# The first expert layer's gather of the tokens x split in two: eight experts in front of the first pass, eight behind the second round

## The chip, the cores and the metric

The kernel runs on one core of a Trainium2 chip. The metric is the device time of one execution in microseconds (us). Before the change it is 2921.58 us, the median of three runs from 2919.12 to 2923.42.

## The reference

Two transformer blocks over 256 tokens x and, in the second block, 256 context tokens. Each of the second block's two layers ends in an expert layer. Each of its 16 experts takes the 32 tokens of each sequence with the highest affinity for it. In the first layer this is done for x and for the context.

```python
def expert_choice_ffn(h, w_router, w1, w3, w2):
    B, T, _ = h.shape
    cap = (EC_CAPACITY_FACTOR * T) // N_EXPERTS          # 32
    aff = jax.nn.softmax((h @ w_router).astype(jnp.float32), axis=-1)
    gate, idx = lax.top_k(jnp.swapaxes(aff, 1, 2), cap)
    bidx = jnp.arange(B)[:, None, None]
    xe = h[bidx, idx]
    hid = jax.nn.silu(jnp.einsum('becd,edf->becf', xe, w1)) * jnp.einsum('becd,edf->becf', xe, w3)
    ye = jnp.einsum('becf,efd->becd', hid, w2) * gate[..., None].astype(h.dtype)
    return jnp.zeros_like(h).at[bidx, idx].add(ye)
...
# in second_block, layer l
x = x + g2 * expert_choice_ffn(h2, moe_router[l], moe_w1[l], moe_w3[l], moe_w2[l])
if need_ctx:
    xc = xc + g2c * expert_choice_ffn(hc2, moe_router[l], moe_w1[l], moe_w3[l], moe_w2[l])
```

## The kernel before

Everything is float32. In the first expert layer (`moe(0)`) a pass works on two experts with 64 tokens each, 32 of the context (s=1) and 32 of x (s=0), so there are eight passes. One pass needs 24 weight chunks of 1 MB, which SyncE's queue loads into a ring of 12 slots; a slot is loaded again once TensorE has used it. Six chunks of the first pass (`EARLY`) go to other places in front of it. Tokens are gathered by products of the token rows `TM` with one-hot columns `PM`: for x, 8 pairs of products of 512 columns for all 16 experts, which VectorE and ScalarE copy to `XE`, with the columns of the first two experts going to `XCUR` as well. The one-hots need x's top 32 of each expert, found by VectorE just before. After the first pass's two up-projections, a loop of 7 rounds does the down-projection of one pass, the up-projections of the next, and the scatter of the first, whose sums VectorE adds up in `MACC`.

Of the kernel before, what the change touches and what calls it, by code (L numbers as in the profile page):

```python
# [164 lines left out]
def two_blocks(nc, T, out):  # L165

    with ExitStack() as ctx:
# [221 lines left out]
        XE = area(0, KT, 2 * NE * CAP)  # L389
        TM = area(8192, 4, D)  # L390
        MACC = [area(8192, KT, 2 * S), area(0, KT, S)]
# [6 lines left out]
        IREP, GREP, IC, GC = area(14152, P), area(14280, P), area(14408, NE), area(14424, NE)  # L398
# [82 lines left out]

        EARLY = [{6: "sx", 7: "hot_c", 12: 10240, 13: "h0", 14: "h1", 15: 8192},
# [4 lines left out]
        def early_row(place, row):  # L489

            if place == "xc":
                return XC[:, 4 * row:4 * row + 4, S:2 * S]
            if place == "hot_c":
                return (flat(PM[:, 2:4, :]), HIDT)[row]
            if place == "sx":
                return SX[:, D * row:D * (row + 1)]
            if place in ("h0", "h1"):
                at = 4 * int(place[1]) + 2 * row
                return flat(H[:, at:at + 2, :])  # L500
            return AR[:, place + D * row:place + D * (row + 1)]

        def early_half(place, row, half):

            v = early_row(place, row)
            return v[:, 2 * half:2 * half + 2, :] if place == "xc" else v[:, 512 * half:512 * half + 512]
# [6 lines left out]
        def xe_view(s, k):  # L513

            return XE[:, k, :].rearrange("p (e s c) -> p e s c", s=2, c=CAP)[:, :, s, :]
# [8 lines left out]
        def _(pe):  # L524
# [394 lines left out]
            def block2_pe():  # L919
# [411 lines left out]

                def gather_pass(name, hot):

                    for half in range(2):
                        b = tiles[f"{name}{half}"][0]
                        for j in range(4):
                            for t in range(2):
                                mm(bank[b][:, j * P:(j + 1) * P], TM[:, t, paired(4 * half + j)], hot(t),
                                   j == 0 and t == 0, t == 1, full[b] if j == 3 and t == 1 else None)  # L1340
# [8 lines left out]
                def moe(l):  # L1349
# [12 lines left out]
                    if l == 0:  # L1362
                        gather_all(1, 5, KT, (4, 5, 6, 7))
                        index_rows(0, 0, 0)
                        gather_all(0, 0, KT, range(8))
                    else:
                        index_rows(1, 0, 0, 0, P)
                        emptied(pe, "ib1.0")
                        for t in range(2):
                            for g in range(2):  # L1370
                                emptied(pe, f"tm1.{t}{g}")
                        for half in range(2):
                            fill(f"m1.p.x{half}", 4 + half)
                        gather_pass("m1.p.x", lambda t: PM[:, t, 0:P])
                        index_rows(1, 0, 7, P, 512)
                    slot_rows(l, 6)
# [47 lines left out]
                    def scatter(i):  # L1424

                        emptied(pe, f"m{l}.ya", i)
                        emptied(pe, f"m{l}.yb", i)
                        pe.wait_ge(pg_ready, before + 1 + i)
                        for k in range(KT):
                            b = fill(f"m{l}.f{k}", k % 4, i, STEP[k % 4])  # L1430
                            mm(bank[b][:, 0:nt], YS[:, k * P:(k + 1) * P], PG[:, 0:nt], True, True, full[b])

                    def up(pre, i):

                        if l == 1:
                            emptied(pe, f"{pre}x0", i)
                            emptied(pe, f"{pre}x1", i)
                        elif i is None:
                            for k in range(KT):
                                emptied(pe, f"xe0.0{k}")  # L1440
                            pe.wait_ge(sig("xcur_c"), 1)
                        else:
                            pe.wait_ge(xcur_ready, 1 + i)
                        by_weights(f"{pre}h1", 0, XCUR, i)
                        by_weights(f"{pre}h3", 2, XCUR, i)
# [4 lines left out]
                    with pe.Fori(0, passes - 1) as i:  # L1450
                        loads.loop(i, groups)
                        if l == 1:
                            for half in range(2):
                                fill(f"m1.x{half}", 4 + half, i, STEP[4 + half])
                            pe.wait_ge(sig("picked"), 1 + i)
                            gather_pass("m1.x", lambda t: PMC[:, t * P:(t + 1) * P])
                        else:
                            for b in (4, 5):
                                pe.wait_ge(free[b], takes[b] + STEP[b] * i)
                        by_weights(f"m{l}.y", 6, HIDT, i)  # L1460
                        up(f"m{l}.", i)
                        scatter(i)
                        turn_hidden(f"m{l}.", i)
                    loads.end(passes - 1)
                    for b in range(8):
                        fills[b] += STEP[b] * (passes - 2)
                        takes[b] += STEP[b] * (passes - 2)
                    emptied(pe, f"m{l}.t0", passes - 2)
                    emptied(pe, f"m{l}.t1", passes - 2)
# [47 lines left out]
        def _(dve):  # L1517
# [351 lines left out]
            def block2_dve():  # L1869
# [302 lines left out]
                def one_hots(l, s, c0=0, c1=512):  # L2172

                    b = filled(dve, f"ib{l}.{s}" if c0 == 0 else f"ib{l}.rest")
                    for t in range(2):
                        ins = ts(PM[:, 2 * s + t, c0:c1], bank[b][:, c0:c1], const("iota_p")[:, t:t + 1], ALU.is_equal)
                    ins.then_inc(free[b], 1)

                def gathered(s, k):

                    b = filled(dve, f"xe0.{s}{k}")
                    v = bank[b][:, :].rearrange("p (e c) -> p e c", c=CAP)
                    if s == 0:
                        dve.tensor_copy(xcur_view(0)[:, k], v[:, 0:2, :])
                    dve.tensor_copy(xe_view(s, k), v).then_inc(free[b], 1)

                def moe(l):
# [25 lines left out]
                    one_hots(l, 0, *((0, 512) if l == 0 else (0, P)))  # L2213
                    if l == 0:
                        for k in range(1, KT, 2):
                            gathered(0, k)
                    else:
                        take("m1.p.x1", XCUR[:, 4 * P:8 * P], lambda b: b[:, :])
                        one_hots(1, 0, P, 512)
# [10 lines left out]
                    def pick(n):  # L2230

                        if l == 0:
                            dve.tensor_copy(XCUR.rearrange("p (k c) -> p k c", c=P),
                                            XE[:, :, bass.ds(n * P, P)]).then_inc(xcur_ready, 1)
# [20 lines left out]
                    def accumulate(i):  # L2256
                        for k in range(KT):
                            b = filled(dve, f"m{l}.f{k}", i)
                            tt(MACC[l][:, k, :], MACC[l][:, k, :], bank[b][:, 0:nt], ALU.add).then_inc(free[b], 1)
# [5 lines left out]
                    with dve.Fori(0, passes - 1) as i:  # L2265
                        pick(i + 1)
# [3 lines left out]
                        gated_hidden(f"m{l}.", i)  # L2270
                        accumulate(i)
                        turned_hidden(f"m{l}.", i)
                        one_hot(i + 1)
                    emptied(dve, f"m{l}.f7", passes - 2)
# [37 lines left out]
        def _(act):  # L2312
# [222 lines left out]
            def block2_act():  # L2535
# [151 lines left out]
                def gathered(s, k):  # L2687
# [3 lines left out]
                    if s == 0:  # L2691
                        f(xcur_view(0)[:, k], v[:, 0:2, :], ACT.Copy)
                    f(xe_view(s, k), v, ACT.Copy).then_inc(free[b], 1)

# [47 lines left out]
                def moe(l):  # L2742
# [13 lines left out]
                    if l == 0:  # L2756
                        for k in range(5, KT):
                            gathered(1, k)
                        for k in range(KT):
                            emptied(act, f"xe0.1{k}")  # L2760
                        f(xcur_view(1), XE[:, :, 0:P].rearrange("p k (e s c) -> p k e s c", s=2, c=CAP)[:, :, :, 1, :],
                          ACT.Copy).then_inc(sig("xcur_c"), 1)
                        for k in range(0, KT, 2):
                            gathered(0, k)
# [19 lines left out]
                    with act.Fori(0, PASSES[l] - 1) as i:  # L2784
# [73 lines left out]
        def _(sp):  # L2858
# [72 lines left out]
            def block2_sp():  # L2931
# [3 lines left out]
                def moe(l):  # L2935
                    groups, passes = experts(l)[2], PASSES[l]

                    def load_early(n, w):
# [7 lines left out]
                        elif place == 8192:  # L2946
                            filled(sp, "xe0.07")
# [8 lines left out]
                        for row in range(2):  # L2956
                            o = early_row(place, row)
                            v = w[:, row, :].rearrange("p (a b) -> p a b", b=S) if place == "xc" else w[:, row, :]
# [21 lines left out]
                    with sp.Fori(0, passes - 1) as i:  # L2980
                        loads.loop(i, groups)
                        one_pass(i + 1)
                    loads.end(passes - 1)
# [81 lines left out]
```

## Time and profile before

| | before |
|---|---|
| time, median of 3 | 2921.58 us |
| time of the profiled execution | 2920.33 us |
| its span in the profile | 2918.1 us |
| TensorE busy (matmul) | 2617.6 us, 90% |
| VectorE busy | 620.2 us, 21% |
| ScalarE busy | 443.2 us, 15% |
| granted TensorE clock, mean | 0.961 |
| HBM read | 695.30 MB, 240 GB/s over the span |
| chain that ended last | TensorE 73%, DMA 21%, VectorE 4% |
| `ring<-moe_w` loads | 368 of 1024 KB |

```text
span 2918.1 us, 29910 instructions
## 1 busy us (share of the span) xinstructions
PE 2617.6 (90%) x12443; PEld 1817.5 (62%) x12443; DVE 620.2 (21%) x1319; ACT 443.2 (15%) x765; POOL 43.8 (2%) x55
## 2 busy tenths in 40 slices
PE   8999899999999999999999999888889988656656
PEld 7887688888888878888876553333334755212212
DVE  2011321013102231113134641111113153000002
ACT  1001310013002320003223520000002132000001
POOL 0000000000000011000000100000000000000000
PEclk9999999999999999999999999999999999788887
DMA  9447584465447477444422147999998216999997
GB/s 305 151 152 238 180 275 150 153 202 188 146 156 245 152 245 181 152 144 151 144 89 85 58 148 318 422 422 422 422 422 293 102 44 240 422 421 422 422 422 303
DMA packets 277469, 700.85 MB, mean 240 GB/s; under 512 B 16696, under 2 KB 199144, under 8 KB 230184
## 3 DMA queue, kind: packets, MB, share of 16 engines
q1 hardware_dynamic: 270320, 686.99, 63.8%
q10 hardware_dynamic: 4944, 8.07, 0.9%
q0 software_dynamic: 2112, 4.46, 0.8%
q8 instruction: 70, 1.15, 0.2%
q14 instruction: 23, 0.19, 0.0%
HBM read 695.30 MB, written 4.06 MB: 240 GB/s over the span
## 4 chain that ended last, share of the span: by engine, by line
PE 73%; DMA 21%; DVE 4%; issue 1%; SPq 1%; ACT 1%; ACTq 0%; DVEq 0%
PE bank L530 71%; DMA ring<-moe_w 20%; PE bank L539 2%; SPq L2867 1%; DVE AR L1527 0%; DVE AR L1530 0%; DVE AR L1539 0%; ACT AR L2316 0%; DVE H L1530 0%; DVE XC L1533 0%; DMA cst<-const 0%; DVE AR L1533 0%; DVE AR L1920 0%; DMA AR<-vec 0%; ACT L2316 0%
## 5 line engine op out<-in xcount | busy, mean ns | idle before, releaser
L530 PE MATMUL bank<-H,ring 128*128 128x256 f32 (+1 forms) x5120 | 1149.6, 385 | 20.0 <-ACT H L2316 8.1
L530 PEld LDWEIGHTS bank<-H,ring 128*128 128x128 f32 (+1 forms) x5120 | 968.9, 190 | 188.8 <-issue 46.7
L530 PE MATMUL bank<-ring,AR 128*64 128x512 f32 (+1 forms) x2960 | 576.8, 697 | 214.0 <-DMA ring<-moe_w 203.1
L530 PEld LDWEIGHTS bank<-ring,AR 128*64 128x64 f32 (+1 forms) x2960 | 189.6, 139 | 582.8 <-issue 567.0
L530 PE MATMUL bank<-AR,ring 128*128 128x256 f32 (+2 forms) x1504 | 333.2, 380 | 5.1 <-DVE AR L1539 5.1
L530 PE MATMUL bank<-AR 128*64 128x256 f32 (+14 forms) x1152 | 308.6, 441 | 19.1 <-DVE AR L2237 6.2
L530 PEld LDWEIGHTS bank<-AR,ring 128*128 128x128 f32 (+2 forms) x1504 | 283.7, 189 | 47.7 <-DVE AR L1539 5.6
L2316 ACT ACTIVATE AR<-bank 128x512 f32<-128x512 f32 (+3 forms) x199 | 115.9, 586 | 1233.3 <-PE bank L530 828.9
L1527 DVE TENSOR_TENSOR AR<-bank,AR 128x512 f32<-128x512 f32 (+2 forms) x105 | 72.3, 689 | 831.6 <-PE bank L530 789.9
L530 PEld LDWEIGHTS bank<-AR 128*128 128x128 f32 (+7 forms) x1152 | 162.4, 185 | 124.7 <-issue 91.9
L2316 ACT ACTIVATE AR<-AR 128x512 f32<-128x512 f32 (+6 forms) x157 | 97.3, 644 | 869.3 <-DVE AR L1527 788.1
L1527 DVE TENSOR_TENSOR AR<-AR,bank 128x512 f32<-128x512 f32 (+1 forms) x112 | 70.4, 630 | 734.3 <-PE bank L530 733.8
L530 PE MATMUL bank<-ring,H 128*128 128x256 f32 (+1 forms) x960 | 172.0, 473 | 0.0
L530 PEld LDWEIGHTS bank<-ring,H 128*128 128x128 f32 (+1 forms) x960 | 120.4, 159 | 43.6 <-issue 29.1
L2316 ACT ACT_TABLE_LOAD x80 | 102.6, 1283 | 13.2 <-DVE AR L1533 5.4
L1527 DVE TENSOR_TENSOR AR<-AR 128x512 f32<-128x512 f32 (+7 forms) x118 | 83.7, 715 | 68.9 <-ACT AR L2316 62.1
L539 PEld LDWEIGHTS bank<-cst,AR 128*128 128x128 f32 (+2 forms) x379 | 45.9, 161 | 65.6 <-issue 34.7
L539 PE MATMUL bank<-cst,AR 128*128 128x128 f32 (+2 forms) x379 | 62.7, 292 | 23.9 <-DMA AR<-vec 9.1
L2316 ACT ACTIVATE AR<-XC 128x512 f32<-128x512 f32 (+1 forms) x84 | 43.7, 544 | 213.1 <-DVE XC L1533 135.2
L1539 DVE COPY AR<-bank 128x512 f32<-128x512 f32 (+3 forms) x52 | 31.9, 630 | 193.7 <-PE bank L530 163.5
L530 PE MATMUL bank<-AR,cst 128*128 128x256 f32 (+3 forms) x174 | 55.7, 446 | 11.9 <-DVE AR L1527 9.6
L1530 DVE TENSOR_SCALAR AR<-AR 128x1 f32<-128x1 f32 (+4 forms) x170 | 49.5, 298 | 31.5 <-ACT AR L2316 26.2
(116 smaller groups left out, 578.1 us busy)
## 6 DMA issues: line engine op xcount, KB each, us to landing
ring<-moe_w SPq DMA_DIRECT2D x368, 1024.0 KB, 16.0
ring<-ffn_w SPq DMA_DIRECT2D x132, 1024.0 KB, 5.3
ring<-ada_w SPq DMA_DIRECT2D x48, 1024.0 KB, 5.2
ring<-m_w_in SPq DMA_DIRECT2D x26, 1024.0 KB, 10.0
ring<-even_w_in SPq DMA_DIRECT2D x24, 1024.0 KB, 5.1
AR<-moe_w SPq DMA_DIRECT2D x18, 512.0 KB, 6.7
ring<-m_w_out SPq DMA_DIRECT2D x8, 1024.0 KB, 9.1
ring<-ple_gate SPq DMA_DIRECT2D x8, 1024.0 KB, 5.1
```

The source lines that it names most:

```text
L530: ins = pe.matmul(o, lhsT, rhs, start=start, stop=stop, skip_group_check=True)
L539: ins = pe.transpose(o, src, ident[0:n, 0:n])
L1527: return dve.tensor_tensor(o, a, b, op)
L1530: return dve.tensor_scalar(o, a, s1, s2, op0, op1) if s2 is not None else dve.tensor_scalar(o, a, s1, None, op0)
L1539: dve.tensor_copy(o, v).then_inc(free[b], 1)
L2316: return act.activation(o, i, func, **kw)
L2867: sp.dma_start(v, src).then_inc(w_in[s], 16)
```

## The change

For x, the one-hot columns of experts 0 to 7 alone (256 of 512) are made in front of the first pass, and 8 pairs of products of 256 columns gather them, two pairs to a bank; each copy to `XCUR` now comes before the copy to `XE` and is what the first pass waits for. The other 256 one-hot columns go to a buffer `PMB`, and their gather stands behind the second round, for which the first two rounds are taken out of the loop, on all engines. `XE` is laid out by sequence first. `TM` of x has to live on until then, so the sum `MACC` moves to `H`, and the early chunk 15 moves from `TM`'s place to the half of `XE` that is not filled yet; its load waits for the context's gather instead of for x's.

```diff
-        XE = area(0, KT, 2 * NE * CAP)
+
+        XE = area(0, 2, KT, NE * CAP)
         TM = area(8192, 4, D)
-        MACC = [area(8192, KT, 2 * S), area(0, KT, S)]
+        MACC = [H[:, :, :], area(0, KT, S)]
         P1, P3 = [area(14464, D), area(10240, D)], [area(15488, D), area(11264, D)]
         PMC = area(14152, S)
         LG, AF, LMX = area(12288, 4, NE), area(12352, 4, NE), area(12416, 8)
         AFT, TV, TI, TIF = area(12424, 512), area(12936, 2, CAP), area(13000, 2, CAP), area(13064, 2, CAP)
         LGT = AFT
         BD = [area(13128 + 512 * (1 - s), 512) for s in range(2)]
-        IREP, GREP, IC, GC = area(14152, P), area(14280, P), area(14408, NE), area(14424, NE)
+        IREP, GREP, IC, GC = area(13128, P), area(13256, P), area(12288, NE), area(12304, NE)
+        PMB = area(13952, 2, S)
...
+        PEELED = [("a", "b"), ()]
+
+
+
+        EARLY = [{6: "sx", 7: "hot_c", 12: 10240, 13: "h0", 14: "h1", 15: "xe"},
                  {6: "sx", 7: 6144, 8: "hot_c", 9: 10240, 10: "xc", 15: 0, 16: 2048, 17: 4096, 19: "h0", 20: "h1"}]
 
         ISSUED = [(*range(7), 8, 9, 10, 11, 16, 17, 13, 14, 7, 12, 15), ()]
...
+            if place == "xe":
+                return XE[:, 0, 4 * row:4 * row + 4, S:2 * S]
...
+                def gather_x(half, banks):
+
+
+                    for j in range(4):
+                        b = fill(f"xh{half}.{j}", banks[j])
+                        for n in range(2):
+                            for t in range(2):
+                                mm(bank[b][:, n * S:(n + 1) * S], TM[:, t, paired(2 * j + n)],
+                                   PMB[:, t, :] if half else PM[:, t, 0:S], n == 0 and t == 0, t == 1,
+                                   full[b] if n == 1 and t == 1 else None)
...
                         gather_all(1, 5, KT, (4, 5, 6, 7))
-                        index_rows(0, 0, 0)
-                        gather_all(0, 0, KT, range(8))
+                        index_rows(0, 0, 0, 0, S)
+                        emptied(pe, "ib0.0")
+                        for t in range(2):
+                            for g in range(2):
+                                emptied(pe, f"tm0.{t}{g}")
+                        gather_x(0, (4, 5, 6, 7))
+                        index_rows(0, 0, 3, S, 512)
                     else:
                         index_rows(1, 0, 0, 0, P)
                         emptied(pe, "ib1.0")
@@ -1373,7 +1396,7 @@
                             fill(f"m1.p.x{half}", 4 + half)
                         gather_pass("m1.p.x", lambda t: PM[:, t, 0:P])
                         index_rows(1, 0, 7, P, 512)
-                    slot_rows(l, 6)
+                    slot_rows(l, (2, 6)[l])
...
-                        elif i is None:
-                            for k in range(KT):
-                                emptied(pe, f"xe0.0{k}")
-                            pe.wait_ge(sig("xcur_c"), 1)
+                        elif n is None:
+                            pe.wait_ge(sig("xcur_first"), 5)
                         else:
-                            pe.wait_ge(xcur_ready, 1 + i)
+                            pe.wait_ge(xcur_ready, 1 + n)
...
-                    with pe.Fori(0, passes - 1) as i:
-                        loads.loop(i, groups)
+                    def one_round(pre, i, n):
+
                         if l == 1:
                             for half in range(2):
                                 fill(f"m1.x{half}", 4 + half, i, STEP[4 + half])
-                            pe.wait_ge(sig("picked"), 1 + i)
+                            pe.wait_ge(sig("picked"), 1 + n)
                             gather_pass("m1.x", lambda t: PMC[:, t * P:(t + 1) * P])
                         else:
                             for b in (4, 5):
-                                pe.wait_ge(free[b], takes[b] + STEP[b] * i)
-                        by_weights(f"m{l}.y", 6, HIDT, i)
-                        up(f"m{l}.", i)
-                        scatter(i)
-                        turn_hidden(f"m{l}.", i)
-                    loads.end(passes - 1)
+                                pe.wait_ge(free[b], takes[b] if i is None else takes[b] + STEP[b] * i)
+                        by_weights(f"{pre}y", 6, HIDT, i)
+                        up(pre, i, n)
+                        scatter(pre, i, n)
+                        turn_hidden(pre, i)
+
+                    for n, name in enumerate(PEELED[l]):
+                        one_round(f"m{l}.{name}.", None, n)
+                    if l == 0:
+                        emptied(pe, "ib0.rest")
+                        gather_x(1, (0, 1, 2, 3))
+                    peeled = len(PEELED[l])
+                    rounds = passes - 1 - peeled
+                    with pe.Fori(0, rounds) as i:
+                        loads.loop(i, groups)
+                        one_round(f"m{l}.", i, i + peeled)
...
+                def gathered_x(j):
+
+                    b = filled(dve, f"xh0.{j}")
+                    v, pair = halves(b), slice(2 * j, 2 * j + 2)
+                    dve.tensor_copy(xcur_view(0)[:, pair], v[:, :, 0:64].rearrange("p k (e c) -> p k e c", c=CAP)).then_inc(sig("xcur_first"), 1)
+                    dve.tensor_copy(XE[:, 0, pair, 0:S], v).then_inc(free[b], 1)
...
-                    one_hots(l, 0, *((0, 512) if l == 0 else (0, P)))
+                    one_hots(l, 0, 0, (S, P)[l])
                     if l == 0:
-                        for k in range(1, KT, 2):
-                            gathered(0, k)
+                        gathered_x(1)
+                        gathered_x(3)
+                        one_hots(0, 0, S, 512)
...
-                            dve.tensor_copy(XCUR.rearrange("p (k c) -> p k c", c=P),
-                                            XE[:, :, bass.ds(n * P, P)]).then_inc(xcur_ready, 1)
+                            for s in range(2):
+                                ins = dve.tensor_copy(xcur_view(s), XE[:, s, :, bass.ds(n * 64, 64)]
+                                                      .rearrange("p k (e c) -> p k e c", c=CAP))
+                            ins.then_inc(xcur_ready, 1)
...
+                    if l == 0:
+                        emptied(dve, "xh0.0")
+                        emptied(dve, "xh0.2")
+                    for n, name in enumerate(PEELED[l]):
+                        one_round(f"m{l}.{name}.", None, n)
+                    if l == 0:
+                        for j in range(4):
+                            b = filled(dve, f"xh1.{j}")
+                            dve.tensor_copy(XE[:, 0, 2 * j:2 * j + 2, S:2 * S], halves(b)).then_inc(free[b], 1)
+                    peeled = len(PEELED[l])
+                    rounds = passes - 1 - peeled
+                    with dve.Fori(0, rounds) as i:
+                        one_round(f"m{l}.", i, i + peeled)
...
+                def gathered_x(j):
+
+                    b = filled(act, f"xh0.{j}")
+                    v, pair = halves(b), slice(2 * j, 2 * j + 2)
+                    f(xcur_view(0)[:, pair], v[:, :, 0:64].rearrange("p k (e c) -> p k e c", c=CAP),
+                      ACT.Copy).then_inc(sig("xcur_first"), 1)
+                    f(XE[:, 0, pair, 0:S], v, ACT.Copy).then_inc(free[b], 1)
...
-                        f(xcur_view(1), XE[:, :, 0:P].rearrange("p k (e s c) -> p k e s c", s=2, c=CAP)[:, :, :, 1, :],
-                          ACT.Copy).then_inc(sig("xcur_c"), 1)
-                        for k in range(0, KT, 2):
-                            gathered(0, k)
+                        f(xcur_view(1), XE[:, 1, :, 0:64].rearrange("p k (e c) -> p k e c", c=CAP),
+                          ACT.Copy).then_inc(sig("xcur_first"), 1)
+                        gathered_x(0)
+                        gathered_x(2)
...
-                        elif place == 8192:
-                            filled(sp, "xe0.07")
```

## Rows read from the trace of the kernel before

**Rows 1.** Timeline of TensorE around the gather of x: start, length, instructions, idle before.

```profile
1740.01 1.12 PE L530 MATMUL bank<-AR,cst 16*128 16x512 f32 x2 [2.20 <-DVE AR L1527]
1742.72 15.40 PE L530 MATMUL bank<-AR 128*128 128x512 f32 x32 [1.60 <-DVE AR L1530]
...
1759.66 10.52 PE L530 MATMUL bank<-ring,AR 128*64 128x512 f32 x48 [1.00 <-DVE AR L2224]
```

**Rows 2.** Busy time by window: length, PE, PEld, DVE, ACT, POOL, TensorE clock, DMA share, GB/s.

```profile
1742.00:1746.00 4.00, 3.28 (x5) 1.52 (x6) 0.58 (x1) 0.00 (x0) 0.00 (x0) 0.57 0.96 350
...
1750.00:1754.00 4.00, 4.00 (x10) 1.77 (x10) 0.82 (x2) 1.00 (x3) 0.00 (x0) 1.00 0.00 0
...
1790.00:1794.00 4.00, 3.87 (x18) 1.61 (x20) 3.48 (x2) 0.00 (x0) 0.00 (x0) 1.00 0.18 74
```

**Rows 3.** Timeline of TensorE in the second and third round.

```profile
1868.28 3.66 PE L530 MATMUL bank<-ring,AR 128*64 128x512 f32 x16 [1.32 <-DMA ring<-moe_w]
...
1891.73 7.13 PE L530 MATMUL bank<-AR 128*128 128x512 f32 x16
```

More of the change, by code:

```diff
@@ L480, in two_blocks @@
         PASSES_BEFORE = [0, PASSES[0]]
-        EARLY = [{6: "sx", 7: "hot_c", 12: 10240, 13: "h0", 14: "h1", 15: 8192},
+        PEELED = [("a", "b"), ()]
+        EARLY = [{6: "sx", 7: "hot_c", 12: 10240, 13: "h0", 14: "h1", 15: "xe"},
                  {6: "sx", 7: 6144, 8: "hot_c", 9: 10240, 10: "xc", 15: 0, 16: 2048, 17: 4096, 19: "h0", 20: "h1"}]
@@ L505, in early_half @@
             v = early_row(place, row)
-            return v[:, 2 * half:2 * half + 2, :] if place == "xc" else v[:, 512 * half:512 * half + 512]
+            return v[:, 2 * half:2 * half + 2, :] if place in ("xc", "xe") else v[:, 512 * half:512 * half + 512]
         def paired(k):
@@ L513, in xe_view @@
         def xe_view(s, k):
-            return XE[:, k, :].rearrange("p (e s c) -> p e s c", s=2, c=CAP)[:, :, s, :]
+            return XE[:, s, k, :].rearrange("p (e c) -> p e c", c=CAP)
         def xcur_view(s):
@@ L1422, in turn_hidden, with scatter, up @@
                                 turn(bank[b][:, j * P:(j + 1) * P], P3[l][:, paired(f)], full[b] if j == 3 else None)
[L1424 to L1428, printed above, removed]
+                    def scatter(pre, i, n):
+                        emptied(pe, f"{pre}ya", i)
+                        emptied(pe, f"{pre}yb", i)
+                        pe.wait_ge(pg_ready, before + 1 + n)
                         for k in range(KT):
-                            b = fill(f"m{l}.f{k}", k % 4, i, STEP[k % 4])
+                            b = fill(f"{pre}f{k}", k % 4, i, STEP[k % 4])
                             mm(bank[b][:, 0:nt], YS[:, k * P:(k + 1) * P], PG[:, 0:nt], True, True, full[b])
-                    def up(pre, i):
+                    def up(pre, i, n=None):
                         if l == 1:
@@ L1458, in moe @@
                             for b in (4, 5):
-                                pe.wait_ge(free[b], takes[b] + STEP[b] * i)
-                        by_weights(f"m{l}.y", 6, HIDT, i)
-                        up(f"m{l}.", i)
-                        scatter(i)
-                        turn_hidden(f"m{l}.", i)
-                    loads.end(passes - 1)
+                                pe.wait_ge(free[b], takes[b] if i is None else takes[b] + STEP[b] * i)
[13 more added lines that the diff above has]
+                        one_round(f"m{l}.", i, i + peeled)
+                    loads.end(rounds)
                     for b in range(8):
[L1466 to L1469, printed above, removed]
+                        fills[b] += STEP[b] * (rounds - 1)
+                        takes[b] += STEP[b] * (rounds - 1)
+                    emptied(pe, f"m{l}.t0", rounds - 1)
+                    emptied(pe, f"m{l}.t1", rounds - 1)
                     by_weights(f"m{l}.z.y", 6, HIDT, None)
@@ L2175, in one_hots @@
                     for t in range(2):
-                        ins = ts(PM[:, 2 * s + t, c0:c1], bank[b][:, c0:c1], const("iota_p")[:, t:t + 1], ALU.is_equal)
+                        hot = PMB[:, t, :] if l == 0 and c0 else PM[:, 2 * s + t, c0:c1]
+                        ins = ts(hot, bank[b][:, c0:c1], const("iota_p")[:, t:t + 1], ALU.is_equal)
                     ins.then_inc(free[b], 1)
@@ L2182, in gathered @@
                     v = bank[b][:, :].rearrange("p (e c) -> p e c", c=CAP)
-                    if s == 0:
-                        dve.tensor_copy(xcur_view(0)[:, k], v[:, 0:2, :])
                     dve.tensor_copy(xe_view(s, k), v).then_inc(free[b], 1)
+                def gathered_x(j):
[3 more added lines that the diff above has]
+                    dve.tensor_copy(XE[:, 0, pair, 0:S], v).then_inc(free[b], 1)
                 def moe(l):
@@ L2254, in turned_hidden, with accumulate @@
                         dve.tensor_copy(HIDT[:, 512:1024], bank[b][:, :]).then_inc(free[b], 1)
-                    def accumulate(i):
+                    def accumulate(pre, i):
                         for k in range(KT):
-                            b = filled(dve, f"m{l}.f{k}", i)
+                            b = filled(dve, f"{pre}f{k}", i)
                             tt(MACC[l][:, k, :], MACC[l][:, k, :], bank[b][:, 0:nt], ALU.add).then_inc(free[b], 1)
@@ L2264, in moe, with one_round @@
                     one_hot(0)
-                    with dve.Fori(0, passes - 1) as i:
-                        pick(i + 1)
+                    def one_round(pre, i, n):
+                        pick(n + 1)
                         if l == 1:
@@ L2269, in moe @@
                             dve.tensor_copy(XCUR[:, 4 * P:8 * P], bank[b][:, :]).then_inc(free[b], 1)
[L2270 to L2274, printed above, removed]
+                        gated_hidden(pre, i)
+                        accumulate(pre, i)
+                        turned_hidden(pre, i)
+                        one_hot(n + 1)
+                    if l == 0:
[11 more added lines that the diff above has]
+                        one_round(f"m{l}.", i, i + peeled)
+                    emptied(dve, f"m{l}.f7", rounds - 1)
                     for k in range(KT):
@@ L2690, in gathered @@
                     v = bank[b][:, :].rearrange("p (e c) -> p e c", c=CAP)
-                    if s == 0:
-                        f(xcur_view(0)[:, k], v[:, 0:2, :], ACT.Copy)
                     f(xe_view(s, k), v, ACT.Copy).then_inc(free[b], 1)
+                def gathered_x(j):
[4 more added lines that the diff above has]
+                    f(XE[:, 0, pair, 0:S], v, ACT.Copy).then_inc(free[b], 1)
                 def odd():
@@ L2783, in moe @@
                     turned(f"m{l}.p.", None)
-                    with act.Fori(0, PASSES[l] - 1) as i:
+                    for name in PEELED[l]:
+                        rows(f"m{l}.{name}.", None)
+                        gate(f"m{l}.{name}.", None)
+                        turned(f"m{l}.{name}.", None)
+                    with act.Fori(0, PASSES[l] - 1 - len(PEELED[l])) as i:
                         if l == 1:
@@ L2957, in load_early @@
                             o = early_row(place, row)
-                            v = w[:, row, :].rearrange("p (a b) -> p a b", b=S) if place == "xc" else w[:, row, :]
+                            v = w[:, row, :].rearrange("p (a b) -> p a b", b=S) if place in ("xc", "xe") else w[:, row, :]
                             sp.dma_start(o, v).then_inc(sig(f"early{list(EARLY[l]).index(n)}"), 16)
@@ L2979, in moe @@
                     first_pass()
-                    with sp.Fori(0, passes - 1) as i:
+                    peeled = len(PEELED[l])
+                    for n in range(peeled):
+                        for w, q, g in parts():
+                            load(w[(n + 1) * groups + g, q], 2, D)
+                    with sp.Fori(0, passes - 1 - peeled) as i:
                         loads.loop(i, groups)
-                        one_pass(i + 1)
-                    loads.end(passes - 1)
+                        one_pass(i + 1 + peeled)
+                    loads.end(passes - 1 - peeled)
                 for s in (1, 0):
```

## The prediction

> Before the first pass TensorE bounds this stage: it gathers x for 15.40 us with nothing beside it [rows 1], and in 1750-1754 us the DMA share is 0.00 [rows 2], since the ring is full and its slots come free only when the first pass uses them. Later the weights bound it: TensorE waits 1.32 us for a load before each 3.66 us of products [rows 3]. So an earlier first pass starts the slots coming free earlier, and the saturated stream, with all that follows, moves with it.
>
> What leaves the path: the gather is halved. Of its 32 records, 5 fell into the first 3.28 us at the clock of 0.57, and the other 27 took 12.1 us, 0.45 each [rows 1, 2]. At half width the slow stretch does 10, and 22 at 0.22 us take 4.9, together 8.2 us: 7.2 saved. The index product of 1.12 us and the one-hots behind it, 1.60 us, are halved too, about 1.0 together. The tail, in which TensorE waited 1.00 us for VectorE's copies [rows 1], loses some 0.4, as the copy to XCUR comes first. Sum: 8.6 us.
>
> What is added: 8 us of gather behind the second round. There the ring has 12 slots, some 30 us of stream at the 2.5 us per chunk that 3.66 + 1.32 us for two chunks gives. Without new slots the stream must bridge the scatter's 7.13 us, the turns and the gather, some 20 us, so it should not pause; TensorE makes the time up from its waits, about 8 us in a round [rows 3]. The early chunk 15 arrives sooner, but the stream pauses with a full ring anyway (share 0.18 at 1790 us [rows 2]), so that brings nothing. The sum's move to H and the split copies are off the path.
>
> The strongest way to slower: straight-line code of the two peeled rounds is fetched behind saturated weight loads and TensorE stalls beyond its slack, or the second gather stops the stream; 15 us of that would end at about 2928 us.
>
> I forecast 2913.0 us, range 2909.5 to 2917.5; chances: faster by over 0.2% 0.86, within 0.2% 0.10, slower 0.04.

## The result and the profile after

| | before | after |
|---|---|---|
| time, median of 8 runs | 2922.34 us | 2912.07 us |
| lowest to highest | 2919.12 to 2924.42 | 2909.74 to 2913.89 |
| ratio, 95% interval | | 0.9964, 0.9954 to 0.9974 |
| time of the profiled execution | 2920.33 us | 2909.74 us |
| its span | 2918.1 us | 2907.6 us |
| first product of the first pass | 1759.66 us | 1748.81 us |

The change makes the kernel 10.3 us faster by the medians; the interval allows 7.6 to 13.4 us. 2913.0 was forecast.

In the fences of the changed kernel, L537 is the helper that stood at L530, and L1559, L1562 and L2372 are those that stood at L1527, L1530 and L2316. In its variants they shift by a line or two (L1558, L1561, L2370), and L2294 there is VectorE's copy of the turned hidden values.

Two lines of the page after show that the totals hardly move:

```profile
PE 2617.8 (90%) x12477; PEld 1821.1 (63%) x12477; DVE 622.1 (21%) x1328; ACT 441.9 (15%) x761; POOL 43.8 (2%) x55
...
HBM read 695.30 MB, written 4.06 MB: 241 GB/s over the span
```

TensorE is busy for 2617.8 us against 2617.6 and the bytes are the same: no work went away, some was only put elsewhere. Where it went, the timeline of TensorE after shows, in the columns of [rows 1]:

```profile
1737.37 0.69 PE L537 MATMUL bank<-AR,cst 16*128 16x256 f32 x2 [2.20 <-DVE AR L1559]
1739.04 8.87 PE L537 MATMUL bank<-AR 128*128 128x256 f32 x32 [0.97 <-DVE AR L1562]
1747.83 0.69 PE L537 MATMUL bank<-AR,cst 16*128 16x256 f32 x2
1748.37 0.51 PE L537 MATMUL bank<-cst,AR 16*128 16x16 f32 x4
1748.81 10.52 PE L537 MATMUL bank<-ring,AR 128*64 128x512 f32 x48
...
1778.93 41.73 PE L537 MATMUL bank<-ring,AR 128*64 128x512 f32 x192 [0.83 <-issue]
1820.59 7.13 PE L537 MATMUL bank<-AR 128*128 128x512 f32 x16
...
1888.15 7.08 PE L537 MATMUL bank<-AR 128*128 128x256 f32 x32
1895.16 34.76 PE L537 MATMUL bank<-ring,AR 128*64 128x512 f32 x160
1931.34 3.65 PE L537 MATMUL bank<-ring,AR 128*64 128x512 f32 x16 [1.42 <-DMA ring<-moe_w]
1936.31 3.65 PE L537 MATMUL bank<-ring,AR 128*64 128x512 f32 x16 [1.31 <-DMA ring<-moe_w]
1939.89 7.13 PE L537 MATMUL bank<-AR 128*128 128x512 f32 x16
...
2221.07 39.19 PE L537 MATMUL bank<-H,ring 128*128 128x256 f32 x116 [4.49 <-ACT H L2372]
```

The last line is the first product of the odd layer, which follows this expert layer; here it serves as the landmark of the stage's end. In the kernel before it is this line:

```profile
2232.49 27.79 PE L530 MATMUL bank<-H,ring 128*128 128x256 f32 x83 [4.49 <-ACT H L2316]
```

From the index product (the product that spreads the chosen tokens' indices for the one-hots) to that landmark it was 2232.49 - 1740.01 = 492.48 us and is now 2221.07 - 1737.37 = 483.70 us: 8.78 us less.

From the start of the index product to that of the first pass it was 1759.66 - 1740.01 = 19.65 us [rows 1] and is now 1748.81 - 1737.37 = 11.44 us: 8.21 us less. The index product and the one-hots give 2.71 - 1.67 = 1.04 us of it. The gather, from its start to the next product, gives 8.79 us now against 15.33, 6.54 us. The tail behind it gives 0.63 us (1.61 to 0.98).

The second half's gather stands whole at 1888.15. Behind it 160 records run without a wait for loads, and at 1931.34 the waits of 1.3 to 1.4 us for the stream are back, as in [rows 3]. The stream itself does not notice; in windows around that gather (columns of [rows 2]) the DMA share stays above 1:

```profile
1880.00:1890.00 10.00, 10.00 (x35) 5.79 (x34) 7.57 (x12) 0.60 (x1) 0.00 (x0) 1.00 1.02 421
1890.00:1900.00 10.00, 10.00 (x49) 6.11 (x49) 3.43 (x6) 0.00 (x0) 0.00 (x0) 1.00 1.02 423
1900.00:1910.00 10.00, 10.00 (x50) 3.39 (x48) 0.00 (x0) 1.19 (x2) 0.00 (x0) 1.00 1.01 420
```

The stream's 420 to 423 GB/s is close to the port ceiling of 435 GB/s that the Trainium skill, "DMA: Bandwidth & Descriptors", section "Where 436 GB/s comes from", gives for 16 ports. The same section says that for transfers between HBM and SBUF the HBM side, about 358 GB/s per core, binds. These loads come from HBM and ran above that, at 420 to 423 GB/s, so that figure did not bind in this run on one core.

One more thing in the profile needs a test. The index product already began 2.64 us earlier than before, with the same work in front of it.

### The profile page after: what moved, and what is told of

Its sections match the earlier page's. It is cut to its first block, busy times and chain, and to the rows that moved or that the text cites. A ratio compares the mean times of both kernels' runs of the same rounds, so it can differ in the third digit from the quotient of the medians.

```text
span 2907.6 us, 29832 instructions
## 1 busy us (share of the span) xinstructions
PE 2617.8 (90%) x12477; PEld 1821.1 (63%) x12477; DVE 622.1 (21%) x1328; ACT 441.9 (15%) x761; POOL 43.8 (2%) x55
## 4 chain that ended last, share of the span: by engine, by line
PE 75%; DMA 18%; DVE 4%; issue 1%; SPq 1%; ACT 1%; ACTq 0%; DVEq 0%
PE bank L537 74%; DMA ring<-moe_w 18%; PE bank L546 2%; SPq L2933 1%; DVE AR L1559 0%; DVE AR L1562 0%; ACT AR L2372 0%; DVE AR L1571 0%; DVE H L1562 0%; DVE XC L1565 0%; DVE AR L1565 0%; DMA cst<-const 0%; DMA AR<-vec 0%; DVE AR L1952 0%; ACT H L2372 0%
## 5 line engine op out<-in xcount | busy, mean ns | idle before, releaser
L537 PE MATMUL bank<-H,ring 128*128 128x256 f32 (+1 forms) x5120 | 1145.6, 384 | 20.2 <-ACT H L2372 8.1
L537 PEld LDWEIGHTS bank<-H,ring 128*128 128x128 f32 (+1 forms) x5120 | 966.4, 190 | 187.5 <-issue 45.4
L537 PE MATMUL bank<-ring,AR 128*64 128x512 f32 (+1 forms) x2960 | 578.7, 701 | 204.0 <-DMA ring<-moe_w 195.9
L537 PEld LDWEIGHTS bank<-ring,AR 128*64 128x64 f32 (+1 forms) x2960 | 187.6, 140 | 575.9 <-issue 561.6
L537 PE MATMUL bank<-AR,ring 128*128 128x256 f32 (+2 forms) x1504 | 334.2, 381 | 5.1 <-DVE AR L1571 5.1
L537 PE MATMUL bank<-AR 128*128 128x256 f32 (+14 forms) x1184 | 309.2, 434 | 18.8 <-DVE AR L2278 6.5
L537 PEld LDWEIGHTS bank<-AR,ring 128*128 128x128 f32 (+2 forms) x1504 | 284.1, 189 | 48.3 <-DVE AR L1571 5.6
L2372 ACT ACTIVATE AR<-bank 128x512 f32<-128x512 f32 (+3 forms) x195 | 114.5, 590 | 1227.2 <-PE bank L537 825.5
L1559 DVE TENSOR_TENSOR AR<-bank,AR 128x512 f32<-128x512 f32 (+2 forms) x105 | 72.3, 689 | 830.5 <-PE bank L537 789.9
L537 PEld LDWEIGHTS bank<-AR 128*128 128x128 f32 (+7 forms) x1184 | 169.8, 187 | 118.1 <-issue 83.9
L2372 ACT ACTIVATE AR<-AR 128x512 f32<-128x512 f32 (+6 forms) x157 | 97.3, 643 | 868.2 <-DVE AR L1559 786.5
L1559 DVE TENSOR_TENSOR AR<-AR,bank 128x512 f32<-128x512 f32 (+1 forms) x56 | 31.7, 573 | 715.3 <-PE bank L537 714.9
L537 PE MATMUL bank<-ring,H 128*128 128x256 f32 (+1 forms) x960 | 172.4, 475 | 0.0
L537 PEld LDWEIGHTS bank<-ring,H 128*128 128x128 f32 (+1 forms) x960 | 120.5, 159 | 43.9 <-issue 29.4
L1559 DVE TENSOR_TENSOR AR<-AR 128x512 f32<-128x512 f32 (+7 forms) x118 | 83.7, 716 | 69.3 <-ACT AR L2372 62.5
L2372 ACT ACTIVATE AR<-XC 128x512 f32<-128x512 f32 (+1 forms) x84 | 43.7, 545 | 214.1 <-DVE XC L1565 135.2
L537 PE MATMUL bank<-AR,cst 128*128 128x256 f32 (+5 forms) x176 | 56.0, 444 | 11.2 <-DVE AR L1559 9.6
L1562 DVE TENSOR_SCALAR AR<-AR 128x1 f32<-128x1 f32 (+4 forms) x170 | 49.5, 298 | 31.5 <-ACT AR L2372 26.2
```

What stands on the lines that cost most here:

```text
L537: ins = pe.matmul(o, lhsT, rhs, start=start, stop=stop, skip_group_check=True)
L1559: return dve.tensor_tensor(o, a, b, op)
L1562: return dve.tensor_scalar(o, a, s1, s2, op0, op1) if s2 is not None else dve.tensor_scalar(o, a, s1, None, op0)
L2372: return act.activation(o, i, func, **kw)
```

## The experiments

**The changed kernel once more.** No edit.

> The changed kernel once more, as the measure for its neighbours and to see how far the stretch in front of the change moves from one execution to the next. In the profile of the changed kernel the product of the one-hots' indices began 2.64 us earlier than in the kernel before, with the same code in front of it; one dip of the clock there (0.91 in 1560-1580 us before, 1.00 after) has part of it. If that is chance, this run's start of that product lies elsewhere than at 1737.37 us, while the distance from it to the first pass (11.44 us) stays within 0.5 us. If it belongs to the changed program, it lies at 1737.4 again. Time: 10.3 us less than before by the runs so far; 8.2 if the 2.64 us were chance.

Measured: 2911.14 us (5 runs) beside 2922.36 us of the kernel before (16 runs), ratio 0.9963 (0.9949 to 0.9976). Its TensorE timeline:

```profile
1741.63 0.69 PE L537 MATMUL bank<-AR,cst 16*128 16x256 f32 x2 [2.20 <-DVE AR L1559]
1743.30 8.87 PE L537 MATMUL bank<-AR 128*128 128x256 f32 x32 [0.97 <-DVE AR L1562]
...
1753.07 10.52 PE L537 MATMUL bank<-ring,AR 128*64 128x512 f32 x48
```

The index product now starts 1.62 us later than before instead of 2.64 us earlier, and the distance to the first pass is 11.44 us again. So the 2.64 us belong to the execution, not to the change, and small gains are read from distances inside the stage. The one to the odd layer's first product repeats less well than the one to the first pass:

```profile
2225.89 14.44 PE L537 MATMUL bank<-H,ring 128*128 128x256 f32 x42 [4.49 <-ACT H L2372]
```

2225.89 - 1741.63 is 484.26 us, 0.56 us more than in the first profile after. But the median did not come down to the 8.2 us that this theory expected; it is 11.2 us below before.

**Both halves in front of the first pass.**

```diff
-        EARLY = [{6: "sx", 7: "hot_c", 12: 10240, 13: "h0", 14: "h1", 15: "xe"},
+        EARLY = [{6: "sx", 7: "hot_c", 12: 10240, 13: "h0", 14: "h1", 15: 8192},
...
                         index_rows(0, 0, 3, S, 512)
+                        emptied(pe, "ib0.rest")
+                        gather_x(1, (4, 5, 6, 7))
...
-                    if l == 0:
-                        emptied(pe, "ib0.rest")
-                        gather_x(1, (0, 1, 2, 3))
...
+                        elif place == 8192:
+                            filled(sp, "xh1.3")
```

VectorE's four copies of the second half move with it.

> Both halves of x are gathered in front of the first pass; everything else of the change stays (256 columns to a product, copies to XCUR first, peeled rounds, sum in H), only that chunk 15 goes back to its old place behind the gather. Theory (the first pass starts earlier, and the stream with it): the second half's products take 7.1 us and their one-hots some 1.3 us more in front of the first pass, so it starts 8.4 us later than in the changed kernel, and the time is 8.4 us above it, about that of the kernel before. Rival (the gain comes from the peeled rounds, the order of copies and the sum's place, and the gather was hidden behind loads): at most 3 us above the changed kernel.

Measured: 2920.64 us (11 runs), ratio to before 0.9993 (0.9984 to 1.0002), 9.5 us above the changed kernel beside it. Its timeline of TensorE:

```profile
1742.26 0.69 PE L537 MATMUL bank<-AR,cst 16*128 16x256 f32 x2 [2.21 <-DVE AR L1558]
1743.92 8.87 PE L537 MATMUL bank<-AR 128*128 128x256 f32 x32 [0.97 <-DVE AR L1561]
1752.72 0.69 PE L537 MATMUL bank<-AR,cst 16*128 16x256 f32 x2
1754.56 7.18 PE L537 MATMUL bank<-AR 128*128 128x256 f32 x32 [1.14 <-DVE AR L1561]
1761.67 0.61 PE L537 MATMUL bank<-cst,AR 16*128 16x16 f32 x4
1762.21 10.52 PE L537 MATMUL bank<-ring,AR 128*64 128x512 f32 x48
...
2234.58 5.70 PE L537 MATMUL bank<-H,ring 128*128 128x256 f32 x14 [4.49 <-ACT H L2370]
```

The first pass starts 19.95 us behind the index product, 8.51 us later than in the changed kernel: 7.18 us of products and 1.14 us of waiting for the one-hots make up nearly all of it. From the index product to the odd layer's first product it takes 2234.58 - 1742.26 = 492.32 us, against 492.48 in the kernel before. By the medians the gain is gone up to what the interval allows, 4.7 us at most. The peeled rounds, the wait for the copies to `XCUR` alone and the sum in `H` were all still in, so the rival falls. Chunk 15 also went back behind the gather; the next run shows that its place costs nothing.

**Chunk 15 late.**

```diff
+                        elif place == "xe":
+                            filled(sp, "xh0.3")
                         elif l == 0:
                             filled(sp, "xe0.17")
```

> The changed kernel, with only the load of early chunk 15 held back until x's first half is gathered, as it was before. Theory: the ring is full at the end of the first pass's early chunks and the stream pauses there anyway, so the pause gets shorter by what the chunk takes and the time stays within 1 us. Rival (part of the gain is the 1 MB that the stream carries in otherwise idle time): 2.5 us slower than the changed kernel.

Measured: 2911.41 us (5 runs) beside the changed kernel's 2911.14: no difference. But the place where the idle time was used is another than expected. Windows of this kernel behind its gather (the first pass starts at 1750.29) and at its early chunks' end:

```profile
1747.00:1751.00 4.00, 4.00 (x22) 3.05 (x22) 1.57 (x4) 2.05 (x3) 0.00 (x0) 1.00 0.10 19
1751.00:1755.00 4.00, 4.00 (x20) 1.29 (x18) 0.48 (x5) 0.00 (x0) 0.00 (x0) 1.00 0.77 243
...
1779.00:1783.00 4.00, 3.17 (x16) 1.48 (x18) 2.57 (x2) 0.40 (x1) 0.00 (x0) 1.00 0.57 238
1783.00:1787.00 4.00, 4.00 (x22) 1.67 (x20) 2.81 (x4) 0.00 (x0) 0.00 (x0) 1.00 0.24 51
```

and of the changed kernel (first pass at 1748.81):

```profile
1746.00:1750.00 4.00, 4.00 (x21) 2.75 (x21) 2.04 (x8) 2.05 (x3) 0.00 (x0) 1.00 0.08 30
1750.00:1754.00 4.00, 4.00 (x20) 1.29 (x18) 0.02 (x1) 0.00 (x0) 0.00 (x0) 1.00 0.00 0
...
1778.00:1782.00 4.00, 3.17 (x17) 1.30 (x18) 3.06 (x2) 0.00 (x0) 0.00 (x0) 1.00 0.57 240
1782.00:1786.00 4.00, 4.00 (x22) 1.69 (x20) 2.32 (x4) 0.00 (x0) 0.00 (x0) 1.00 0.34 98
```

The late chunk fills the time between the gather's end and the first freed slot, where the changed kernel's stream stands at 0.00. The pause at the end of the early chunks is there in both. The MB never stood in the way of a ring load.

**No second gather.** The products of the second half and VectorE's copies of them are left out, so the passes of experts 8 to 15 compute with what lies in `XE`.

```diff
                         emptied(pe, "ib0.rest")
-                        gather_x(1, (0, 1, 2, 3))
...
-                        for j in range(4):
-                            b = filled(dve, f"xh1.{j}")
-                            dve.tensor_copy(XE[:, 0, 2 * j:2 * j + 2, S:2 * S], halves(b)).then_inc(free[b], 1)
```

> The changed kernel without the second half's gather and its copies behind the second round: x's columns for experts 8 to 15 are left as they are in the buffer (the data of chunk 15), all products and loads of the passes stay. Theory: the ring of 12 slots bridges the gather and TensorE makes it up from its waits within one or two rounds, so the time stays within 1 us of the changed kernel, and the loads stay at a share of 1.0 in both. Rival (the second gather costs part of what the first gives): faster, by up to the 7.1 us of its products.

Measured: 2913.32 us (6 runs), ratio 0.9968 (0.9956 to 0.9981), 2.2 us above the changed kernel beside it and so outside the 1 us expected, on the side where no cost of the gather can be. Its stage is not longer: from the index product to the odd layer's first product it takes 483.66 us, against 483.70 and 484.26 in the two profiles of the changed kernel. So nothing in this stage shows the 2.2 us; whether they are chance was not settled, and the two intervals overlap. The timeline of TensorE around the place of the gather:

```profile
1739.04 0.69 PE L537 MATMUL bank<-AR,cst 16*128 16x256 f32 x2 [2.20 <-DVE AR L1558]
...
1891.11 20.82 PE L537 MATMUL bank<-ring,AR 128*64 128x512 f32 x96 [1.18 <-DVE AR L2294]
1913.08 3.65 PE L537 MATMUL bank<-ring,AR 128*64 128x512 f32 x16 [1.15 <-DMA ring<-moe_w]
...
1937.93 3.65 PE L537 MATMUL bank<-ring,AR 128*64 128x512 f32 x16 [1.31 <-DMA ring<-moe_w]
1941.51 7.13 PE L537 MATMUL bank<-AR 128*128 128x512 f32 x16
```

It has six waits for loads where the changed kernel has two, and reaches that round's scatter 1941.51 - 1739.04 = 202.47 us behind the index product; the changed kernel takes 1939.89 - 1737.37 = 202.52 us. Once the round is over, the gather costs 0.05 us, no more than these distances vary by.

**The kernel before once more.** No edit.

> The kernel before once more, for a second profile. By its one profile, the way from the product of the one-hots' indices to the odd layer's first product took 492.48 us, and 483.66 to 484.26 us in the changed kernel and its variants; the stretches in front of it and behind it differ by some us from one execution to the next. Theory: the distance is 492.5 us again within 0.5 us, and the start of the index product lies between 1737 and 1743 us, as it did in the five profiles of changed kernels; what the medians show over 8.2 to 8.8 us is then chance in the other stretches. Rival (the changed program also saves in front of or behind the expert layer): the index product of this run lies above all of those five, or its way from the odd layer's first product to the end is longer than theirs, 686.5 to 688.5 us.

Measured: 2922.73 us (10 runs), ratio 1.000 (0.999 to 1.001). The index product, the first pass and the odd layer's first product in TensorE's timeline:

```profile
1740.57 1.12 PE L530 MATMUL bank<-AR,cst 16*128 16x512 f32 x2 [2.19 <-DVE AR L1527]
...
1760.20 10.52 PE L530 MATMUL bank<-ring,AR 128*64 128x512 f32 x48 [1.00 <-DVE AR L2224]
...
2233.05 7.28 PE L530 MATMUL bank<-H,ring 128*128 128x256 f32 x21 [4.49 <-ACT H L2316]
```

2233.05 - 1740.57 is 492.48 us, to the digit what it was in the first profile. The 483.66 to 484.26 us hold for the four profiles of kernels whose second half is gathered late or not at all; with both halves in front it was 492.32. The index product lies among the five of the changed kernels (1737.37 to 1742.26), and the rest, 2920.4 - 2233.05 = 687.35 us, among theirs (686.5 to 688.5). Both of the rival's signs are absent.

## Why the prediction was right

**Cause.** The forecast put the gain down to an earlier first pass, because the weight loads can only go on when the first pass frees slots of the ring of 12 load buffers. That is what happened. From the index product (which spreads the chosen tokens' indices for the one-hots) to the first pass the changed kernel takes 11.44 us, before it took 19.65. With both halves gathered in front again and the rest of the change kept, it took 19.95 us, and the time went back to 2920.64 us against 2911.14 for the change and 2922.36 before it. So the main cause of the 10.3 us is that half of x's gather, with half of its one-hots, left the way to the first pass: 8.2 us, which the saturated weight stream then carried to the end of the stage. From the index product to the odd layer's first product it was 492.48 us in both profiles before and 483.70 and 484.26 us in the two after, 8.2 to 8.8 us less; with both halves in front it was 492.32 us.

**The gather's half: 7.2 us forecast, 6.5 measured.** The forecast halved the gather's products in front of the first pass and took 7.2 us off for it. The direction was right; this term was too large. It let ten half-width records run in the first 3.3 us, at the low clock, because five full-width ones had a start in that window. The weight loads in the timeline of the kernel before show the true spacing (a window of it, 1743 to 1745 us, stands below them, with the granted clock in the third column from the end):

```profile
1743.71 0.34 PEld L530 LDWEIGHTS bank<-AR 128*128 128x128 f32 x1 [0.52 <-issue]
1744.56 0.34 PEld L530 LDWEIGHTS bank<-AR 128*128 128x128 f32 x1 [0.52 <-issue]
...
1746.37 0.20 PEld L530 LDWEIGHTS bank<-AR 128*128 128x128 f32 x1 [0.23 <-issue]
1746.80 0.20 PEld L530 LDWEIGHTS bank<-AR 128*128 128x128 f32 x1 [0.23 <-issue]
```

```profile
1743.00:1745.00 2.00, 2.00 (x3) 0.87 (x3) 0.00 (x0) 0.00 (x0) 0.00 (x0) 0.50 1.01 363
```

The records start 0.85 us apart at a granted clock of 0.50 and 0.43 us apart at 1.00, so in 3.3 us at the low clock about four fit at full width and eight at half, not ten. The first half's gather took 8.87 us; that of the second half behind the second round, the same 32 records but all at the full clock, took 7.08. The full-clock level is 2.4 GHz and the low one 1.2. At the full clock, halving saves 32 times 0.43 less 7.1, 6.7 us, and the low stretch costs about the same in both kernels. The Trainium skill, "TensorE: Matmul & The Clock Gate", section "Wait — 56ns, not 53.3ns?", gives 426.7 and 215.7 ns from start to start for a matmul of 512 columns at the two levels. The float32 records here, 0.85 and 0.43 us apart, are at twice those.

**Index product and one-hots: about 1.0 us forecast, 1.04 measured. The tail: 0.4 forecast, 0.63 measured.** The tail is the time between the gather and the first pass, where TensorE waited for VectorE's copies. It no longer does: the index product of the other half and the slot rows, 0.98 us together, cover the copy to `XCUR`. The forecast, and the account of the change above it, gave as the reason that this copy now comes first. It came before the copy to `XE` in the kernel before, too (there VectorE's last copy to `XCUR` began at 1758.16 us and that to `XE` at 1758.30, ending at 1758.98). What is new is that the first pass waits for the copies to `XCUR` alone and no longer for those to `XE`.

**Nothing lost later: right.** The second gather was forecast to be bridged by the ring and made up from TensorE's waits. The DMA share stayed above 1.00 around it. The time without a weight product was 14.9 us, not the 20 or so that the forecast allowed for. The round behind it had two waits for loads instead of the six of a kernel without that gather, and reached its scatter 202.52 us behind the index product, against 202.47 us. The 7.08 us of gather put back the round's down-projection by only 5.7 us: without it, 2.29 us lie between the turns' start and the down-projection, 1.18 us of them waiting for a copy; with it 7.96 us, and the copy is hidden. The forecast's way to a slower kernel, code of the peeled rounds that arrives too late, did not show: from the first pass to the scatter of round one the changed kernel is 0.7 us faster.

**The early chunk brings nothing: right, for a wrong reason.** One early chunk of 1 MB could be loaded before x's gather instead of behind it. The forecast held that the pause of the stream at a full ring, 30 us on, would swallow it. Held back until behind the gather, the chunk was loaded in the gap before the first slot came free, where the stream stands still anyway, and the time was 2911.41 us against 2911.14. The later pause was there with and without it.

**Not forecast: 0.7 us in the first round.** From the first pass to the scatter of round one it is 71.78 us instead of 72.45. In the kernel with both halves in front it is 71.76, so this does not come from moving the gather. Part of it lies in front of the first round: its down-projection starts 2.40 us after the turns' start, against 2.76 us before (1778.93 - 1776.53 and 1790.13 - 1787.37). Also gone is a wait of 0.41 us for a load at the end of that round. Taking the rounds out of the loop is the likely cause: within the changed kernel the second round, still straight-line code, starts 1.95 us after its turns (1829.51 - 1827.56), and a later round in the loop 2.30 us (1949.16 - 1946.86). It was not tested alone. With it the stage is 8.9 us ahead at the third round's scatter (202.52 us behind the index product instead of 211.38), more than the 8.2 us that the first pass starts earlier; in one of the two profiles of the change 0.6 us of that was gone by the end of the stage.

**What stays open.** The traces inside the stage give 8.2 to 8.8 us, the medians 10.3 and 11.2. The interval of the ratio (7.6 to 13.4 us) includes the traces' figure, but chance alone is an unlikely reason: the mean of all 13 executions of the changed kernel is 10.5 us below that of the 24 of the kernel before beside them, with a standard error of 0.6 us. Some 2 us are thus unexplained. The profiles do not show them elsewhere. Over seven profiles the stretch in front of the index product moves by 4.9 us and the one behind the odd layer's first product by 2.9, neither with a steady difference. The last part in front, from a product that waits 0.73 us for ScalarE (at 1679.20 us before, 1676.56 after) to the index product, took 60.80 or 60.81 us in all seven.

**Luck in the number.** The forecast of 2913.0 us lies 0.9 us from the measured 2912.07, closer than its working deserves. Its sum was 8.6 us and the medians moved by 10.3; the median of the kernel before also came out 0.8 us higher than the 2921.58 that it started from. Inside the stage, 8.6 us agrees with the 8.2 to 8.8 of the traces partly because errors cancel: the gather's term was 0.7 us too large, the tail's 0.2 too small, and 0.7 us in the first round was not forecast.

## What to carry to other kernels

Where a saturated load stream stands behind a short serial stretch, look at what the stretch must finish before the first buffer is released. Here the 8.2 us taken out were kept to the end of the stage, and 7.1 us of work put into a later round cost nothing that the traces show, as the ring spanned the pause and TensorE had waited for loads in that round. Move only what the first rounds do not need, and check the ring's depth in time (slots times the time of one load) against the longest stretch without a release. For small gains compare distances between two landmarks in the traces; in this kernel's stage they repeated to 0.1 us or better up to the third round's scatter and to 0.6 us up to its end, where whole spans of the same kernel moved by 5 us.

## What the runs showed of the hardware

The same instructions took different times in different executions, along with the granted clock. In 1560 to 1580 us the seven profiles had a mean granted clock of 0.91, 0.91, 0.92, 0.93 and three times 1.00, always with 16.95 us of busy time in matmuls. One group of 16 records behind an idle time of 3.05 us took 5.38 us in the first four and 3.69 us in the other three. Between one profile of the kernel before and one of the changed kernel this alone moved what follows by 1.7 us, with no change in that code.

An upper bound on the ring's patience was not found: the longest stretch of TensorE without a weight product here, scatter, turns and second gather, took 1895.16 - 1880.23 = 14.9 us, and the stream went on at 420 to 423 GB/s.
